# ScalarE's order of work in the up blocks: half of block b+1, half of block b+2, then the read of block b

## What was changed

A new helper makes the second half of block b+1 and the first half of block b+2. It takes the place of `split_hi(act, blk + 1, ...)` in every loop outside the attention heads. The first half of block 2 of each part is made behind the norm, and the loops that end a part make only the second half of the last block. Ahead of the attention heads one half is no longer made (it has been), behind them one half is made before the sigmoid table is loaded. In `best_lists` VectorE waits for `soft_in`, a count that it raises itself, where it begins rounds 1 to 3.

```diff
+        def ahead_hi(act, b, r, between=None, last=False):
+            split_hi_half(act, b, r, 1)
+            if between:
+                between()
+            if not last:
+                split_hi_half(act, b + 1, (r + 1) % 4, 0)
...
                 norm_hi(act, vec[:, V_MIXG:V_MIXG + DC])
+                split_hi_half(act, 2, 2, 0)
                 act.wait_ge(w_used, used(0))
...
                     def body(k, blk, ring, n, i):
-                        split_hi(act, blk + 1, (ring + 1) % 4)
+                        ahead_hi(act, blk + 1, (ring + 1) % 4)
                         act.wait_ge(w_used, used(blk))
...
-                split_to(2 * B_AT, 2 * B_AT + 1)
                 exps(0, 0)
...
                 swa_hi(4)
+                split_to(2 * (B_BR + 9), 2 * (B_BR + 9) + 1)
                 table_of(act, ch, ACT.Sigmoid)
                 sigmoids(16)
...
                 def ahead(k, blk, ring, n, i):
-                    split_hi(act, blk + 1, (ring + 1) % 4)
-                    part_hi(act, src, k + 1, (ring + 1) % 2)
+                    ahead_hi(act, blk + 1, (ring + 1) % 4, lambda: part_hi(act, src, k + 1, (ring + 1) % 2))
...
-                split_hi(act, MIX_BLOCKS, MIX_BLOCKS % 4)
+                split_hi_half(act, MIX_BLOCKS, MIX_BLOCKS % 4, 1)
...
                     table_of(act, ch, ACT.Exp)
-                    split_hi(act, B_U + end + 2, (B_U + end + 2) % 4)
+                    ahead_hi(act, B_U + end + 2, (B_U + end + 2) % 4)
...
                 def best_lists(r, behind_first):
                     dve.sem_clear(s_top)
+                    if r:
+                        dve.wait_ge(soft_in.sem, soft_in.base + r)
```

More of the change, by code:

```diff
@@ L682, in mix_scalar @@
                         blk = n * 4 + (T_DQ + i)
-                        split_hi(act, blk + 1, (i + 1) % 4)
+                        ahead_hi(act, blk + 1, (i + 1) % 4)
                         if i % 2:
@@ L703, in mix_scalar @@
                     for i in range(4):
-                        split_hi(act, n * 4 + (T_DV + i) + 1, (i + 1) % 4)
+                        ahead_hi(act, n * 4 + (T_DV + i) + 1, (i + 1) % 4)
                         if i % 2:
@@ L718, in mix_scalar @@
                 for b in (48, 49):
-                    split_hi(act, b + 1, (b + 1) % 4)
+                    ahead_hi(act, b + 1, (b + 1) % 4)
                     for m in range(4 * (b - 48), 4 * (b - 48) + 4):
@@ L813, in mix_scalar @@
                 for k in range(8, 16):
-                    split_hi(act, B_BR + k + 1, (B_BR + k + 1) % 4)
+                    ahead_hi(act, B_BR + k + 1, (B_BR + k + 1) % 4)
                     if k in (8, 10, 11):
@@ L826, in mix_scalar @@
                         act.activation(o_hi[:, 8 + c:12 + c, :], proj[:, T_DQ + c:T_DQ + c + 4, :], ACT.Copy).then_inc(o_hi_done.sem, 1)
-                blocks_loop(act, B_BR + 16, 4, lambda k, blk, ring, n, i: split_hi(act, blk + 1, (ring + 1) % 4))
+                blocks_loop(act, B_BR + 16, 4, lambda k, blk, ring, n, i: ahead_hi(act, blk + 1, (ring + 1) % 4))
                 src = lambda k: one(mix[:, bass.ds(k, 1), :])
@@ L1406, in plain @@
                 def plain(first, count):
-                    blocks_loop(act, B_U + first, count, lambda k, blk, ring, n, i: (split_hi(act, blk + 1, (ring + 1) % 4), read_gelu(k + first, ring)))
+                    blocks_loop(act, B_U + first, count, lambda k, blk, ring, n, i: (ahead_hi(act, blk + 1, (ring + 1) % 4), read_gelu(k + first, ring)))
                 for r in range(N_ROUNDS):
@@ L1416, in peer_scalar @@
                         ring, u = (B_U + k) % 4, (k - at - 2) // 2
-                        split_hi(act, B_U + k + 1, (ring + 1) % 4)
+                        ahead_hi(act, B_U + k + 1, (ring + 1) % 4)
                         if (k - at) % 2 == 0 and u < heads:
@@ L1431, in peer_scalar @@
                             k, ring = n * 4 + (pick + i), (B_U + pick + i) % 4
-                            split_hi(act, k + (B_U + 1), (ring + 1) % 4)
+                            ahead_hi(act, k + (B_U + 1), (ring + 1) % 4)
                             if i == 3:
@@ L1438, in peer_scalar @@
                     plain(end - 4, 4)
-                    split_hi(act, B_U + end + 1, (B_U + end + 1) % 4)
+                    ahead_hi(act, B_U + end + 1, (B_U + end + 1) % 4)
                     act.wait_ge(cand_top.sem, cand_top.base + ROUND_UNIT[r] + heads)
@@ L1484, in ahead @@
                 def ahead(k, blk, ring, n, i):
-                    split_hi(act, blk + 1, (ring + 1) % 4)
-                    part_hi(act, src, k + 1, (ring + 1) % 2, N_DENSE)
+                    stream_ends = layer + 1 == DEPTH and isinstance(blk, int) and blk == PEER_BLOCKS - 2
+                    ahead_hi(act, blk + 1, (ring + 1) % 4, lambda: part_hi(act, src, k + 1, (ring + 1) % 2, N_DENSE), stream_ends)
                 def eights(first, end):
@@ L1499, in peer_scalar @@
                 if layer + 1 < DEPTH:
-                    split_hi(act, PEER_BLOCKS, PEER_BLOCKS % 4)
+                    split_hi_half(act, PEER_BLOCKS, PEER_BLOCKS % 4, 1)
                 for c in range(DC):
```

## The program it belongs to

```python
for l in range(2):
    h = rms_norm(x, norm_mix_g[l])
    proj = h @ w_in[l]                                  # 1024 x 6400: 50 blocks of weights
    o_lru, o_diff, o_swa = ...                          # recurrence, differential and windowed attention
    gates = sigmoid(h @ w_gate[l] + b_gate[l])          # 24 blocks
    up = einsum('bsnw,nwd->bsnd', branches, w_branch[l])  # 24 blocks
    x = x + sum(gates * up) @ w_out[l]                  # 8 blocks
    h2 = rms_norm(x, norm_ffn_g[l])
    q = h2 @ peer_wq[l]                                 # 16 blocks
    idx, g = top16 of the product keys of q, and their softmax
    x = x + sum_k g * gelu(h2 . u[idx]) * v[idx]        # u: 128 blocks, v: 128 blocks
out = rms_norm(x, final_norm_g)
```

## Where the time went without the edit

| what | before |
|---|---|
| time, median of 3 runs | 2319.24 us |
| the profiled execution's own time | 2320.88 us |
| its span in the trace | 2319.1 us |
| PE busy | 2243.8 us (97%) |
| DVE busy | 1766.6 us (76%) |
| ACT busy | 1421.4 us (61%) |
| POOL busy | 688.4 us (30%) |
| mean granted TensorE clock | 0.996 of full |
| L291, w_hi on ACT, 1512 of them | 626 ns each |
| L304, w_lo on DVE, 1512 of them | 687 ns each |
| DMA, mean of the span | 223 GB/s |
| DMA, 870 to 1160 us (value blocks, layer 0) | 314 GB/s |

### Profiler output for the unedited kernel

One profiled execution on the slowest core, in us unless ns is written; L12 is line 12 of the kernel. 1 busy time (PEld: TensorE's weight loads), 2 busy tenths in 40 slices (PEclk: granted clock), 3 DMA queues, 4 the chain that ended last, 5 costly groups with the idle time before them and its releaser, 6 DMA issues.

```text
span 2319.1 us, 52214 instructions
## 1 busy us (share of the span) xinstructions
PE 2243.8 (97%) x17262; PEld 2147.5 (93%) x17274; DVE 1766.6 (76%) x4086; ACT 1421.4 (61%) x3260; POOL 688.4 (30%) x545
## 2 busy tenths in 40 slices
PE   8999999999999999999999999999999999999998
PEld 8988998999999989999999989989999998899998
DVE  5657775578887689989856577755788877888997
ACT  5577765556655656655555777655656557566555
POOL 0000200046777432243100011000576774322430
PEclk9999999999999999999999999999999999999999
DMA  6555745467776679999644666454677775899995
GB/s 225 194 194 198 240 152 191 156 189 190 191 199 183 173 282 341 337 316 339 242 157 155 203 208 229 162 187 161 181 199 190 195 186 149 320 340 336 320 347 183
DMA packets 191045, 518.25 MB, mean 223 GB/s; under 512 B 56988, under 2 KB 67412, under 8 KB 190676
## 3 DMA queue, kind: packets, MB, share of 16 engines
q1 hardware_dynamic: 123540, 414.76, 51.3%
q0 software_dynamic: 64512, 100.82, 16.8%
q10 hardware_dynamic: 2880, 1.34, 0.2%
HBM read 497.73 MB, written 21.66 MB: 224 GB/s over the span
## 4 chain that ended last, share of the span: by engine, by line
PE 84%; DVE 6%; ACT 4%; issue 4%; DMA 2%; POOL 0%; ACTq 0%; DVEq 0%; POOLq 0%; SPq 0%
PE bank L322 18%; PE bank L324 17%; PE bank L323 17%; PE bank L369 16%; PE bank L370 8%; DVE w_lo L304 2%; ACT w_hi L291 1%; DMA raw<-stream 1%; ACT L387 1%; PE bank L1120 1%; PE bank L441 1%; DVE hot L1743 1%; PE bank L1132 1%; PE bank L1788 1%; PE bank L1105 1%
## 5 line engine op out<-in xcount | busy, mean ns | idle before, releaser
L304 DVE TENSOR_TENSOR w_lo<-raw,w_hi 128x512 fp32r<-128x512 f32 x1512 | 1012.8, 687 | 462.2 <-ACT w_hi L291 447.8
L291 ACT ACTIVATE w_hi<-raw 128x512 fp32r<-128x512 f32 x1512 | 904.6, 626 | 338.6 <-PE bank L370 208.5
L322 PE MATMUL bank<-h_hi,w_hi 128*128 128x224 f32 (+1 forms) x3360 | 946.3, 282 | 23.2 <-DVE w_lo L304 17.4
L324 PE MATMUL bank<-h_hi,w_lo 128*128 128x224 f32 (+1 forms) x3360 | 933.2, 278 | 0.0
L323 PE MATMUL bank<-h_lo,w_hi 128*128 128x224 f32 (+1 forms) x3360 | 933.2, 278 | 0.0
L322 PEld LDWEIGHTS bank<-h_hi,w_hi 128*128 128x128 f32 x3360 | 645.6, 192 | 36.7 <-DVE w_lo L304 17.7
L369 PE MATMUL bank<-a_two,w_hi 128*128 128x448 f32 x2032 | 643.1, 375 | 13.9 <-DVE a_two L459 13.6
L323 PEld LDWEIGHTS bank<-h_lo,w_hi 128*128 128x128 f32 x3360 | 645.8, 192 | 1.1 <-issue 0.5
L324 PEld LDWEIGHTS bank<-h_hi,w_lo 128*128 128x128 f32 x3360 | 645.7, 192 | 0.0
L1305 POOL DMA_INDIRECT spread_w<-mass,cell_at x256 | 440.1, 1719 | 381.6 <-DVE mass L1628 228.3
L370 PE MATMUL bank<-a_two,w_lo 128*128 128x224 f32 x2032 | 539.0, 265 | 0.0
(11 more groups left out here) (238 smaller groups left out, 2217.5 us busy)
## 6 DMA issues: line engine op xcount, KB each, us to landing
raw<-stream SPq DMA_DIRECT2D x756, 512.0 KB
spread_w<-zeros POOLq DMA_DIRECT2D x32, 512.0 KB, 3.9
h_hi<-spread_w POOLq DMA_DIRECT2D x32, 512.0 KB, 8.0
hank<-rel_hankel SPq DMA_DIRECT2D x16, 256.0 KB, 3.0
spread_w<-mass,cell_at POOLq DMA_INDIRECT x256
rel_hankel<-rel_line SPq DMA_DIRECT2D x16, 192.0 KB
hank<-rel_hankel SPq DMA_DIRECT2D x16, 128.0 KB, 2.9
A<-subkeys SPq DMA_DIRECT2D x2, 1024.0 KB, 4.9
```

The costliest lines, as they stand in the source:

```text
L291: act.activation(w_hi[:, (ring % 2) * 2 + k, :], raw[:, slot, sub, 512 * k:512 * k + 512], ACT.Copy).then_inc(w_hi_done, 1)
L304: dve.tensor_tensor(w_lo[:, q, :], raw[:, slot, sub, 512 * k:512 * k + 512], w_hi[:, q, :].bitcast(F32), ALU.subtract).then_inc(w_parts, 1)
L322: pe.matmul(ps, hi, rhs_hi(4 * k + c), start=first, stop=False)
L324: ins = pe.matmul(ps, lo, rhs_hi(4 * k + c), start=False, stop=last)
```

## Timing with the edit

The edit saved 0.84% of the run time.

The changed kernel takes 2299.40 us (median of 4 runs, 2297.75 to 2303.00), where the kernel before takes 2319.28 (4 runs, 2319.2 to 2319.62). The ratio is 0.9916, with a 95% interval of 0.9899 to 0.9933: 0.84% faster, or 19.9 us. Measured once more, on another chip, it was 2300.55 against 2318.74 us, ratio 0.9919 (0.9905 to 0.9932).

What follows compares the result with a forecast made beforehand. TensorE was taken as the bound, busy 2243.8 of 2319.1 us. Waits for w_lo were to fall by 9.7 us in the first kind of block and 5.7 us in the mixers, together 15.4 us: 2304 us, range 2296 to 2313.

Steps and rivals of the forecast that it cites:

- the 0.99 us wait behind the load at 115.5 us should go, and those like it: Layer 0: TensorE idles 0.99 us until 118.69; with the change w_lo ends near 118.6, needed only at 119.1.
- the 20.9: TensorE waiting for w_lo at a block's first matmul: 20.9 us in 28 waits over both layers.
- 85% of 11.4 us in the `u` blocks: First layer's second part: 5.7 us in 9 waits, so 11.4 us in two layers, of which 9.7 us should go.
- 60% of 9.5 us in the mixers: Mixers: the other 9.5 us of w_lo waits, some behind VectorE's own side work, of which 5.7 us should go.
- the limit of 75 us: TensorE busy 2243.8 of 2319.1 us: about 75 us idle is all that an order of ScalarE's work can touch.
- the first of those halves has been made before the read: Layer 0's table load: next block's first w_hi half precedes ScalarE's bank read, leaving only the second half behind the load.
- the value blocks keep their order and their 13.6 us of waits for `a_two`: Value and output blocks: ScalarE's order stays second half, a_hi, next first half, so 13.6 us of a_two waits stay.
- The way to no gain: Value blocks, over 310 GB/s: if the weight stream sets the pace, time about 2319 us; chance within 0.2% is 0.11.
- The small risk: An earlier first half wants its weights half a block sooner; no size was given.

## Review

### Why the prediction was right, and where it was not

The cause. The gain of 19.9 us (18.2 on a second chip) arises, within what these runs can tell, at ScalarE's table loads, the instructions that change its activation function. With the new order at the table loads alone, and the old one in all other blocks, the kernel took 2301.15 us, against 2300.55 for the full change and 2318.74 before, on one chip. In the `u` blocks (the first 128 blocks of each layer's retrieval weights) of the two layers this kernel took 356.5 and 356.7 us and the full change 356.5 and 356.6, against 360.8 and 360.9 before; with the new order everywhere but at the loads they took 360.5 and 361.2. At such a load ScalarE is not available for about 1.5 us, and before the change both halves of the next block's weights stood behind it. Now the first half is made before the read, in time in which ScalarE was waiting for TensorE.

The time. 2304 us was predicted, with a range of 2296 to 2313, and 2299.4 was measured. The direction and the mechanism hold: a half made ahead of ScalarE's read takes away TensorE's wait behind a table load. That the sum came near is partly luck, as one error made it too large and others too small:

- The step "the 0.99 us wait behind the load at 115.5 us should go, and those like it": it went. The waits for w_lo over the span fell from 20.9 to 10.5 us. But the 0.99 us are not in the 20.9: that row counts the waits at another line of the kernel, and those of this kind, in the blocks of `dv` (a part of the input projection), have their own row, 2.0 us in 2 waits, which the sum left out. They went too.
- The step that sized this, 85% of 11.4 us in the `u` blocks and 60% of 9.5 us in the mixers, 15.4 us together, took too much of what was named. 10.4 us of it went. In layer 0's `u` blocks two waits of the nine stayed, at 0.89 and 1.60 us, because they hang on VectorE's own side work and not on ScalarE; the prediction took off 40% in the mixers with such waits in mind, and 15% here. The named waits there fell from 5.7 to 2.5 us, by 56% and not 85%.
- What it left out besides the 2.0 us in the `dv` blocks: TensorE's waits for `v_swa`, an operand of the windowed attention, which fell by 1.0 us, and the hidden part of every stall. (Its waits for `pr`, an operand of an attention, fell by 1.2 us, but stood at 2.3 us, as before, in a kernel with the new order and no loads in the rounds; that fall isn't shown to be the change's.) The profile draws a matmul 0.27 us long where the next starts after 0.11, so a stall of 0.84 us is named 0.67, and one below 0.16 us is not named at all. PE idle time, which the prediction gave as the limit of 75 us, is therefore too small a bound: it fell by 15.6 us where the span fell by 20.1. The time in which no weight load is drawn was 171.6 us, and 19.7 us of it went. By stage the `u` blocks gave 8.6 us where 9.7 was predicted, and the mixers 8.7 where 5.7 was. The two traces differ by 2.7 us more that the order doesn't explain: 1.6 in `wq` blocks, from a stretch of lower TensorE clock that only the trace of before has there, and 1.1 in value blocks, which is within what two traces of one kernel differ by.
- The step "the first of those halves has been made before the read" held, and it matters that it says the read and not only the load. With the half between the read and the load the kernel took 2306.71 us, 11.2 less than before, and TensorE then lost 0.47 us in a retrieval round waiting for the read of its bank. The half has to be ahead of the read.
- The step "the value blocks keep their order and their 13.6 us of waits for `a_two`" held: 13.6 us before and after.
- The way to no gain, a shorter run handed back in the value blocks to the weight stream, did not come about: the lead over the trace of before is 11.2 and 20.1 us where the value blocks begin in the two layers, and 12.3 and 20.1 where they end. The small risk, weights wanted half a block sooner, does not show in these times either.

With the 16 table loads of the retrieval rounds left out of both kernels, the change was worth 10.7 us (2305.63 to 2294.96 us) in place of 19.9 or 18.2. The difference, 7.5 to 9.2 us, is the part of the gain that hangs on those loads. The other 14 loads written by hand, and the automatic ones, are in the mixers and behind `wq`.

Not settled: with the new order in all blocks but those at table loads the kernel took 2314.39 us against 2317.93. None of these 3.5 us shows in the `u` blocks; layer 1's mixer took 367.3 us in place of 368.5, where the full change took 365.1. Some come from a `w_hi` that in this edit stands ahead of a loop and so starts 0.29 us sooner behind a load (0.26 to 0.36 us at three loads of layer 0's mixer). The rest was not taken apart.

### What to carry to other kernels

Where an in-order engine prepares data for the bottleneck and at times has a long single instruction, look for idle time of that engine ahead of it, and put the next piece of preparation there; immediately in front of the long instruction is not as good, because it pushes everything behind it back. Here the first placing was worth 17.6 us and the second 11.2, and doing it only in those places was worth as much as doing it in every block (18.2), within what the runs resolve. Ask of each named wait which engine was late: those behind VectorE's side work did not move. Size a TensorE stall by the distance between the starts of neighbouring matmuls, or by idle time of its weight loads, and not by the idle time of PE. To set two kernels side by side, take the same stretch of both traces at the same granted clock: that resolved a few tenths of a us, where medians resolved 2 or 3.

### What the runs showed of the hardware

A table load took 1283 ns each time, in all 30 written by hand in the trace of before, and the instructions around it followed closely. At one of them: read from 524.29 for 0.36 us, load at 524.66, the one-column activation behind it at 525.96, next real work at 526.19, so 1.5 us in all. The Trainium skill, "ScalarE: Activation LUTs", section "What ACT_TABLE_LOAD costs", gives 1283 ns for the load, which this trace confirms, and a drain of about 1380 ns on top, 2.66 us together. No drain of that length shows here: the load starts 0.01 us after the read before it ends. The measurement decides.

In the kernel before ScalarE stood idle for 0.29 us between the activation behind a table load and the first work of a loop, in 8 places (2.3 us together); with the same work ahead of the loop 0.04 us passed between the two.

The runs of the changed kernel spread by up to 5 us (2297.75 to 2303.00), those of the kernel with the new order everywhere but at table loads by 7.5 (2312.37 to 2319.87), and the mean granted clock goes roughly with it: in the second measurement of the changed kernel 2297.65 us at 0.998 and 2301.28 at 0.997, in the first 2297.99 at 0.998 and 2303.00 at 0.996. A stretch of lower clock behind a norm was seen in some executions and not in others, after the same idle time of TensorE: in layer 1 one trace of the changed kernel has a granted clock of 0.50 from 1516 to 1518 us and the other 1.00 in the same window, after 2.13 and 2.14 us of idle time. Such a stretch lengthened the part behind the norm from 50.6 to about 52.0 us.
